# Full-height attention products, and expert outputs combined by indirect transfers

### What does this kernel compute?

```python
def moe_swiglu(h, w_router, w_gate, w_up, w_down):
    ...
    top_v, top_i = lax.top_k(logits, TOP_K)
    gates = jax.nn.softmax(top_v, axis=-1)
    combine = jnp.sum(jax.nn.one_hot(top_i, N_EXPERTS, dtype=jnp.float32) * gates[..., None], axis=1)
    out = jnp.zeros_like(t)
    for e in range(N_EXPERTS):
        ye = swiglu(t, w_gate[e], w_up[e], w_down[e])
        out = out + combine[:, e:e + 1].astype(t.dtype) * ye
```

```python
        s = jnp.einsum('bqhcd,bkhcd->bhcqk', qi, kk).astype(jnp.float32) * scale
        ...
        a = p[:, :, 0] - lam * p[:, :, 1]
        outs.append(jnp.einsum('bhqk,bkhd->bqhd', a.astype(v.dtype), vv))
```

### What was edited?

The differential keys are kept in `kb_pad`, one copy for each (head, half), in which all rows but its own 32 are zero; the score product then takes all 128 rows of the queries. The meta tile is computed with 128 query rows (16 meta and 112 real tokens, whose results are not used). In the expert stage ScalarE copies y to `y_rows`, GpSimd stores that to a scratch tensor in DRAM, and after the last expert four indirect transfers fetch each token's two rows; VectorE multiplies them by the gates and adds them to `acc`. The scatter products, the transposes of `pick`, the splitting of y and the additions in the loop are gone.

```diff
-            nq = TOKENS[qt][1] - TOKENS[qt][0]
+            nq = P
...
-                        at = B_QK * (2 * (h % 2) + i)
-                        r = slice(at, at + B_QK)
-                        ql, kr = q_b[r, h // 2, t0:t1], k_b[r, h // 2, k0:k1]
+                        ql, kr = q_b[:, h // 2, t0:t1], kb_pad[:, 4 * (h // 2) + 2 * (h % 2) + i, k0:k1]
...
+                if name[:2] == "kb":
+                    dst = [(slice(B_QK * i, B_QK * i + B_QK), kb_pad[:, 4 * int(name[2]) + i, t0:T]) for i in range(4)]
+                    dve.wait_ge(keys_zeroed, l + 1)
...
+                G.memset(kb_pad[:, :, :], 0.0).then_inc(keys_zeroed, 1)
+                pool.wait_ge(keys_zeroed, l + 1)
...
-            def scatter(i, ago=0):
...
-                        pe.matmul(ps[b][:, :], slots, y_hi[:, cols], start=True, stop=False)
-                        pe.matmul(ps[b][:, :], slots, y_lo[:, cols], start=False, stop=True).then_inc(
-                            bank_full[b], 1)
...
-                    if s == 0 and scatter_last:
-                        scatter(i, 1)
...
-                        o = reopen("pt")
-                        for t in range(2):
-                            ins = pe.transpose(o[:, t * P:(t + 1) * P], pick[:, t, :], ident)
-                        ends(ins, "pt")
...
-                    nc.scalar.copy(y_hi[:, half * WIDE:(half + 1) * WIDE], ps[b][:, :]).then_inc(y_rounded, 1)
+                    nc.scalar.copy(y_rows[:, half * WIDE:(half + 1) * WIDE], ps[b][:, :]).then_inc(bank_drained[b], 1)
...
-            def split_y(i, ago=0):
...
-            def add_outputs(i, ago=0):
...
-                        V.scalar_tensor_tensor(a, ps[b][:, :], gate_now[:, t:t + 1], a, ALU.mult,
-                                               ALU.add).then_inc(bank_drained[b], 1)
...
+            for t in range(2):
+                a = acc[:, t, :]
+                for j, g in ((t, rt[:, 6 + t:7 + t]), (2 + t, rt[:, 8 + t:9 + t])):
+                    dve.wait_ge(row_taken[j], 16)
+                    ins = V.scalar_tensor_tensor(a, taken_rows[:, j, :], g, a, ALU.mult, ALU.add)
+                    if j < 2:
+                        ins.then_inc(first_added, 1)
+                        dve.wait_ge(first_added, t + 1)
+                ins.then_inc(out_ready, 1)
...
+            def store_y(i):
+                for half in range(2):
+                    b, n = expert_job(f"y{half}", i)
+                    pool.wait_ge(bank_drained[b], n)
+                pool.dma_start(y_dram[bass.ds(i * CAP, CAP), :], y_rows[:, :]).then_inc(y_stored, 16)
+
+            def take_rows(rounds):
+                pool.wait_ge(y_stored, 16 * rounds)
+                pool.wait_ge(rows_known, 1)
+                for j in (0, 2, 1, 3):
+                    pool.indirect_dma_start(taken_rows[:, j, :], None, y_dram[0:rounds * CAP, :],
+                                            bass.IndirectOffsetOnAxis(ap=row_u[:, j:j + 1], axis=0)).then_inc(
+                                                row_taken[j], 16)
```

More of the change, by code:

```diff
@@ L124, in key_tiles, with query_rows @@
     return [REAL0, REAL1] if group == "A" else [META, REAL0, REAL1]
+def query_rows(qt):
+    t0 = TOKENS[qt][0]
+    return t0, t0 + P
 def bias_column(qt):
@@ L345 @@
     if _s == 1:
-        EXPERT_JOBS += [("pt", 7), ("y0", 4), ("y1", 5)]
-EXPERT_JOBS += [("te0", 7), ("te1", 6), (f"tr{_last}", 7), ("sc00", 1), ("sc01", 3), ("sc10", 6), ("sc11", 4)]
+        EXPERT_JOBS += [("y0", 4), ("y1", 5)]
+EXPERT_JOBS += [("te0", 7), ("te1", 6), (f"tr{_last}", 7)]
 EXPERT_USES = [sum(b == x for _, x in EXPERT_JOBS) for b in range(8)]
@@ L354, in build @@
 def build(nc, x, meta_tokens, bias_table, onehot, mask_row, consts, params, w_in, w_out, w_gate, w_up, w_down,
-          e_gate, e_up, e_down, out, dist_dram):
+          e_gate, e_up, e_down, out, dist_dram, y_dram):
     bank_of, bank_uses = plan_banks()
@@ L397, in build @@
         h_lo = place("h_lo", [P, KT, T], sum(sizes[:3]), F32R)
+        kb_pad = place("kb_pad", [P, 8, T], split_at + 2 * SLOTS * UNIT + (KT + 4) * T)
         k_pad = place("k_pad", [P, 4, T], split_at + 2 * SLOTS * UNIT + KT * T)
@@ L438, in build @@
         q_b = part([P, 2, T])
-        k_b = part([P, 2, T])
         v_all = part([P, 3, 2 * HD + B_HEADS * B_V])
@@ L477, in build @@
         logits_t = part([P, SEQ])
-        pick_t = place("pick_t", [P, SEQ], arena_base + arena_at[0], F32R)
-        arena_at[0] += SEQ
         silu = part([P, WIDE])
         hid = part([P, WIDE])
[L483 to L486, removed]
+        y_rows = part([P, D])
         route = part([P, 3, 2 * (ROUNDS + 1)])
         cur = part([P, 2, 2])
-        gate_now = part([P, 2])
         lg = part([P, 2, N_EXPERTS])
@@ L496, in build @@
         rt = part([P, 16])
+        row_no = part([P, 2, N_EXPERTS])
+        beyond = part([P, 2, N_EXPERTS])
+        chosen = part([P, 4, N_EXPERTS])
+        row_of = part([P, 4])
         assert sum(sizes[:4]) + arena_at[0] <= hid_end
@@ L505, in build @@
         most = sb("most", [P, 2], I32)
+        row_u = sb("row_u", [P, 4], U32)
+        taken_rows = ring[:, 0:2, :].rearrange("p a (b d) -> p (a b) d", d=D)
         ps = [ctx.enter_context(nc.psum_tensor(f"bank{b}", [P, 512], F32)) for b in range(8)]
@@ L542, in build @@
         zeros_set = sem("zeros_set")
+        keys_zeroed = sem("keys_zeroed")
         count_ready = sem("count_ready")
         pick_ready = sem("pick_ready")
-        gates_taken = sem("gates_taken")
-        y_rounded = sem("y_rounded")
+        rows_known = sem("rows_known")
+        y_copied = sem("y_copied")
+        y_stored = sem("y_stored")
+        row_taken = [sem(f"row_taken{j}") for j in range(4)]
+        first_added = sem("first_added")
+        out_ready = sem("out_ready")
         unit_rounded = sem("unit_rounded")
@@ L625, in unit_weights @@
             return ring[:, (n // 2) % RING, (n % 2) * UNIT:(n % 2 + 1) * UNIT]
-        def acc_done(i):
-            b, n = expert_job("sc11", i)
-            return bank_drained[b], n
         def unit_free(n, i):
@@ L710, in _ @@
                         stream_expert(p * N_EXPERTS + e, e, False)
-                sp.wait_ge(*acc_done(ROUNDS - 1))
-            sp.wait_ge(*acc_done(N_EXPERTS - 1))
             for t in range(2):
+                sp.wait_ge(out_ready, t + 1)
                 sp.dma_start(out[0, t * P:(t + 1) * P, :], acc[:, t, :]).then_inc(out_stored, 16)
@@ L845, in scores_of @@
                 g, qt, h = u
-                t0, t1 = TOKENS[qt]
+                t0, t1 = query_rows(qt)
                 kts = key_tiles(g, qt)
@@ L874, in output_of @@
                     k0, k1 = TOKENS[kt]
-                    cols = P if nq == P else k1 - k0
+                    cols = P
                     ins = pe.transpose(o[0:cols, kt * P:kt * P + nq], pr[0:nq, at:at + cols],
@@ L1105, in _, with expert @@
                 drained(pe, ("te", half))
-            def scatter(i, ago=0):
-                for name in ("pt", "y0", "y1"):
-                    b, n = expert_job(name, i, before=ago * EXPERT_USES[EXPERT_JOB[name][0]])
-                    pe.wait_ge(bank_drained[b], n)
-                for t in range(2):
[L1113 to L1119, removed]
-                        pe.matmul(ps[b][:, :], slots, y_hi[:, cols], start=True, stop=False)
-                        pe.matmul(ps[b][:, :], slots, y_lo[:, cols], start=False, stop=True).then_inc(
-                            bank_full[b], 1)
-            def expert(i, scatter_last):
+            def expert(i):
                 def reopen(name):
@@ L1194, in expert @@
                     into("up", s)
-                    if s == 1:
-                        o = reopen("pt")
-                        for t in range(2):
-                            ins = pe.transpose(o[:, t * P:(t + 1) * P], pick[:, t, :], ident)
-                        ends(ins, "pt")
                     if s == EXP_STEPS - 1:
@@ L1214, in expert @@
                     read_out(f"te{half}")
-            expert(0, False)
+            expert(0)
             with pe.Fori(1, N_EXPERTS) as e:
-                expert(e, True)
-            scatter(N_EXPERTS - 1)
+                expert(e)
             pe.wait_ge(count_ready, 1)
@@ L1223, in _ @@
                 with pe.Fori(N_EXPERTS, ROUNDS) as i:
-                    expert(i, False)
-                    scatter(i)
+                    expert(i)
         @block.scalar
@@ L1370, in _ @@
                     if fin and fin[0] == "B":
-                        nq = TOKENS[fin[1]][1] - TOKENS[fin[1]][0]
+                        nq = P
                         m = gs.index(fin)
@@ L1410, in _, with copy_y @@
                             square_of(l + 1, 0, 2 * s + 1)
-            def round_y(i, ago=0):
+            def copy_y(i, ago=0):
                 for half in range(2):
@@ L1462, in expert @@
                     if n == SLOTS - 1 and copy_last:
-                        round_y(i, 1)
```

(67 more changed lines are left out.)

### What does the profiler show before the change?

The page is one execution under the profiler, slowest core; times in us unless marked ns, Lnnn a source line. Parts: engine busy times, 40 slices in busy tenths (PEclk is TensorE's granted clock), DMA queues, the critical chain, the costliest instruction groups (busy, mean ns, idle before and its releaser), DMA issues.

```text
span 1575.3 us, 23681 instructions
## 1 busy us (share of the span) xinstructions
PE 1509.4 (96%) x8204; PEld 1289.7 (82%) x8204; DVE 1213.4 (77%) x1562; ACT 1009.9 (64%) x1339; POOL 51.6 (3%) x67
## 2 busy tenths in 40 slices
PE   6998899999898899999999999999999999999997
PEld 5986799999887778878888888888888887888886
DVE  5646455444757488989989989889989898988996
ACT  4445344433445468777778767777777877776874
POOL 0050000000032000000000000000000000000000
PEclk9986999999998999999999999999999999999999
DMA  9510255555321499989989989999999998998960
GB/s 308 177 54 1 80 162 186 170 162 178 108 81 55 162 354 359 376 313 366 366 315 363 376 320 356 366 339 342 362 350 338 361 371 315 359 373 311 367 240 28
DMA packets 207593, 416.26 MB, mean 264 GB/s; under 512 B 6496, under 2 KB 63000, under 8 KB 207528
## 3 DMA queue, kind: packets, MB, share of 16 engines
q1 hardware_dynamic: 206544, 412.18, 74.1%
q0 software_dynamic: 432, 1.69, 0.3%
q10 hardware_dynamic: 552, 1.53, 0.3%
HBM read 414.31 MB, written 1.07 MB: 264 GB/s over the span
## 4 chain that ended last, share of the span: by engine, by line
PE 86%; DVE 7%; issue 3%; ACT 3%; DMA 0%; DVEq 0%; SPq 0%; ACTq 0%
PE bank L1155 12%; PE bank L1153 12%; PE bank L1154 12%; PE bank L1180 6%; PE bank L1182 6%; PE bank L1181 6%; PE bank L748 5%; PE bank L746 5%; PE bank L747 5%; PE bank L1096 2%; PE bank L1165 1%; PE bank L894 1%; PE bank L970 1%; PE bank L858 1%; PE bank L973 1%
## 5 line engine op out<-in xcount | busy, mean ns | idle before, releaser
L1741 DVE TENSOR_TENSOR w_lo<-ring,w_hi 128x1024 fp32r<-128x1024 f32 x672 | 796.7, 1221 | 104.7 <-ACT w_hi L1428 94.7
L1428 ACT CAST w_hi<-ring 128x1024 fp32r<-128x1024 f32 x672 | 700.4, 1053 | 211.0 <-PE bank L1155 109.3
L1153 PE MATMUL bank<-w_hi,te_hi 128*128 128x512 f32 x896 | 353.5, 395 | 1.7 <-DVE arena L1788 1.7
L1155 PE MATMUL bank<-w_hi,te_lo 128*128 128x512 f32 x896 | 349.9, 391 | 0.0
L1154 PE MATMUL bank<-w_lo,te_hi 128*128 128x512 f32 x896 | 349.0, 390 | 0.0
L1518 DVE TENSOR_TENSOR t_lo<-ring,t_hi 128x1024 fp32r<-128x1024 f32 (+1 forms) x103 | 121.8, 1202 | 107.3 <-ACT t_hi L1256 107.3
L1155 PEld LDWEIGHTS bank<-w_hi,te_lo 128*128 128x128 f32 x896 | 168.2, 188 | 35.9
L1153 PEld LDWEIGHTS bank<-w_hi,te_hi 128*128 128x128 f32 x896 | 168.3, 188 | 35.6 <-issue 1.8
L1154 PEld LDWEIGHTS bank<-w_lo,te_hi 128*128 128x128 f32 x896 | 168.4, 188 | 34.3
L1180 PE MATMUL bank<-w_hi,hid_hi 128*128 128x512 f32 x448 | 179.8, 401 | 2.3 <-DVE hid_lo L1870 2.3
L1182 PE MATMUL bank<-w_hi,hid_lo 128*128 128x512 f32 x448 | 176.9, 395 | 0.0
(11 more groups left out here) (223 smaller groups left out, 1877.9 us busy)
## 6 DMA issues: line engine op xcount, KB each, us to landing
ring<-in_w_exp_gate SPq DMA_DIRECT2D x112, 1024.0 KB, 6.4
ring<-in_w_exp_up SPq DMA_DIRECT2D x112, 1024.0 KB, 6.8
ring<-in_w_exp_down SPq DMA_DIRECT2D x112, 1024.0 KB, 6.7
ring<-in_w_in SPq DMA_DIRECT2D x14, 1024.0 KB, 8.8
ring<-in_w_ffn_gate SPq DMA_DIRECT2D x11, 1024.0 KB, 5.4
ring<-in_w_ffn_up SPq DMA_DIRECT2D x11, 1024.0 KB, 5.3
ring<-in_w_out SPq DMA_DIRECT2D x8, 1024.0 KB, 5.2
ring<-in_w_ffn_down SPq DMA_DIRECT2D x8, 1024.0 KB, 5.3
```

What stands on the lines that cost most here:

```text
L1153: pe.matmul(o[:, :], te_hi[:, k, :], hi[:, cols], start=k == 0, stop=False)
L1155: ins = pe.matmul(o[:, :], te_lo[:, k, :], hi[:, cols], start=False, stop=k == KT - 1)
L1428: nc.scalar.copy(w_hi[:, n % SLOTS, :], unit_weights(n)).then_inc(unit_rounded, 1)
L1741: V.tensor_tensor(w_lo[:, n % SLOTS, :], unit_weights(n), w_hi[:, n % SLOTS, :].bitcast(F32), ALU.subtract).then_inc(unit_split, 1)
```

### How long did it take before?

| | before |
|---|---|
| median of 3 runs | 1578.41 us (1577.32 to 1581.94) |
| the profiled execution's own time | 1577.15 us |
| span of its profile | 1575.3 us |
| TensorE busy | 1509.4 us (96%) |
| VectorE busy | 1213.4 us (77%) |
| ScalarE busy | 1009.9 us (64%) |
| GpSimd busy | 51.6 us (3%) |
| mean granted TensorE clock | 0.975 |
| GB/s in most slices of the expert stage | 311 to 376 |
| store of 18.7 KB by GpSimd's queue, issue to landing | 4.5 us |
| store of 512 KB by SyncE's queue, issue to landing | 4.6 us |

### What happened to the run time?

Change in run time: -0.88%.

The changed kernel takes 1564.80 us (median, 1564.12 to 1565.88), the kernel before 1579.17 us beside it (1577.32 to 1581.94). The ratio is 0.9912 with a 95% interval of 0.9900 to 0.9925: 14 us less.

What follows compares the result with a forecast made beforehand. TensorE was taken to set the pace in the expert stage. From 1578.4 us, minus 15 for the expert stage, plus 11 behind the last expert, minus 6 in attention, gave about 1568 us, range 1556 to 1580.

Steps and rivals of the forecast that it cites:

- The stream: Expert stage: scatter products, transposes and waits removed, some 2.2 us per expert, about 15 us over seven experts, all on the path.
- its 5 us of relief: Expert stage: VectorE loses some 5 us of work per expert, which it did not need because TensorE sets the pace.
- The end: Behind the last expert: store to DRAM, four gathers, one add and output store in a row, ending near 1586, 11 us given back.
- Store and gathers: Behind the last expert: GpSimd's store to DRAM estimated at 5 to 6 us, four indirect gathers of 512 KB at 7 to 9.
- one add and the same 6.3 us of store: Behind the last gather: one addition of 1.4 us, then the output's store, as long as before at 6.3 us.
- The prediction's way to a slower kernel: Clock stays as it is; store and gathers by software queue cost 22 us instead of 11, about 1585 us; chance of slower 0.09.
- the mechanism as feared: Attention: full clock could give back up to 15 us, but several falls may only move, so 6 us counted.
- The stretches at half clock: Attention, behind 16-row meta units and 32-row products: some 45 us run at about half clock.
- both engines busy 70 to 80%: Attention's half-clock stretches: VectorE and ScalarE are busy 70 to 80%, which limits what a full clock gives back.
- Small terms: Zeroing kb_pad (about 2 us on GpSimd) and six more small VectorE operations per layer, under TensorE's projections: under 1 us.

### Why was the prediction right, and where it was not?

**The main cause.** The kernel gained because the scatter and its additions left the expert stream: the seven experts behind the first became 2.49 us shorter each, 17.4 us in all (879.4 us between the first and the last copy of y became 862.0, and were 862.0 again with the expert part alone). The new end behind the last expert takes 8.2 us of it back. The rest, 3.7 us in the two profiles and 5.2 us by the medians, comes from a higher granted clock in attention, which goes with the zero-padded keys. The direction and the time (1568 forecast, range 1556 to 1580, measured 1564.8) held.

**The stream: about right in size, with one step wrong.** The prediction took TensorE as the only pace and put 2.2 us on each expert; measured are 2.49. Putting eight products back alone into the changed kernel cost 1.81 us per expert, so TensorE's stream does set the pace. The step that failed is that VectorE "did not need" its 5 us of relief. Putting seven VectorE operations of about the same length back, and no products, cost 20.5 us in the whole time. TensorE stood still for 1.8 us in each of seven experts, because `w_lo` came late; five of them lost 2.4 to 2.5 us and two lost 4.0, in which the clock fell to half behind the standstill (2.87 us in the mean, 882.1 us between the copies). The kernel before had the products and the VectorE work and lost 2.49: the costs lie over each other, not one behind the other. So the work on VectorE alone costs as much as the whole gain of the stream. That taking the products alone out of the kernel before would have gained nothing is what this suggests; it was not run, and the operations put back touch SBUF alone and took 4.3 us in their burst where those of before took 4.0. VectorE's mean busy share of 90% (217.5 of 240 us), and no product that waited for `w_lo`, hid that VectorE was a second bound, met in a burst.

**The end: mis-sized, 11 us forecast and 8.2 measured.** Store and gathers were estimated at 12 to 15 us and took about 14 with the first three additions under way (1544.1 to the start of the last addition near 1558.1). The term that was mis-sized is "one add and the same 6.3 us of store": only 3.0 us of output store were left behind the last addition, because each half of the output now has a wait of its own and the first was sent while the second was being added. The prediction's way to a slower kernel set 22 us "of store and gathers" against 11; its 11 was what the whole end gives back, not the 12 to 15 us of store and gathers. By the fit of the Trainium skill (DMA: Bandwidth & Descriptors, "Anatomy of one DMA — SWDGE (gpsimd) path"), 2.0 us plus bytes over 436 GB/s, a store of 512 KB would take an estimated 3.2 us; here it took 4.2 from the record of its issue to the next one's start, and the measured number counts.

**Attention: the mechanism as feared, the size about right.** The prediction counted 6 us where up to 15 looked possible, since the falls of the clock might only move. In the two profiles attention gave 3.4 us, by the medians about 5. Two of its readings were off. The stretches at half clock were about 50 us and not 45: the granted clock was 0.74 over 93 to 165 us and 0.89 over 470 to 530 us. And both engines busy 70 to 80% is true of 130 to 140 us alone; in 100 to 105 us ScalarE was busy 30%, in 500 to 510 us VectorE 51% and ScalarE 34%.

In 100 to 105 us the clock went from 0.50 to 1.00 while VectorE was busy 4.93 of 5 us. With the meta tile's full rows alone the clock rose in 100 to 120 us from 0.70 to 0.91 and fell in 120 to 160 us from 0.74 and 0.66 to 0.62 and 0.53; that kernel took 2.8 us more. The padded keys alone gave 3.5 us, and taking them out of the changed kernel cost 6.2 us. That the padding raises the clock is shown both ways, and in every execution of these four kernels: the kernel before had a mean clock of 0.969 to 0.977 (26 executions) and 0.979 to 0.985 with the padded keys (8), the changed kernel 0.978 to 0.979 (4) and 0.967 to 0.970 without them (5). Over 93 to 165 us the profiles have 0.83 to 0.91 in the four kernels with padded keys and 0.74 in all four with 32-row keys. What in the product brings it about is open.

**Why the parts do not add up.** Alone the padded keys, the full meta tile and the expert part gave 3.5, -2.8 and 6.8 us, together 14.4 (13.2 when taken from the median of the same 26 executions of the kernel before). The kernels with 32-row keys vary in themselves. Of 26 executions of the kernel before, 13 had a mean clock of 0.973 to 0.977 (1575.2 to 1577.9 us) and 13 had 0.969 to 0.971 (1578.1 to 1582.6 us). The profile that the prediction was read from had 0.975, with a clock of 0.89 at 490 to 500 us; four kernels with 32-row keys were profiled, and in the three that are not the kernel before it was 0.50 there, at unchanged instructions. All four kernels with padded keys that were profiled show 0.84 to 0.94 at that place. So the kernel before was read at its better half. In the expert part alone, three of four executions took 1571.0 to 1571.7 us and one, at the highest mean clock of the four, 1567.3; if these are the same two courses, the expert part gave 7.9 us in the one and 9.4 in the other, and the 6.8 is in part the draw of four executions. With one execution in the faster course this is not shown. The Trainium skill (TensorE: Matmul & The Clock Gate, "What's actually happening") says that one kernel starts with a different number of products at the lower clock from run to run; the 26 executions show such a spread too, in their mean clock, and in the profiles it lies in the middle of the kernel. Its table there gives the lower level to an idle TensorE. Here the measurement differs: with the keys of the changed kernel back at 32 rows, TensorE is busy 2.46 of 3.00 us in 481 to 484 us at 1.00, and 10.00 of 10.00 us in 490 to 500 us at 0.50, where each product also takes longer.

Small terms: clearing `kb_pad` (1.93 us on GpSimd) and the extra writes of the keys show no wait on the path, as forecast. One layer's part of attention moves by about 1 us between executions of the same instructions (layer 0 ended at 420.87 us before and at 419.96 us with the expert part alone), so the split between the layers is no finer than that.

### What carries over to other kernels?

Before work is taken off the busiest engine, count what the next engine does in the same stretch, in bursts and not as a mean: with a lead of four units of 1.22 us, a burst of 4.3 us stopped an engine whose longest wait had been 0.3 us. To find out whether two costs add up, put each back alone. A gain of a few microseconds in a stretch at half clock should be read from many executions with their mean clock beside them, since one profile shows one of the kernel's possible courses.

### What did the runs show of the hardware that was not expected?

- A zero-padded product of 128 rows costs TensorE next to no time over one of 32 rows: over the same mix of shapes the fastest, median and slowest differential product are 176, 392 and 822 ns with padded keys and 171, 385 and 817 ns with 32 rows (the clock differs in part). The Trainium skill says the same (TensorE: Matmul & The Clock Gate, "Why this matters for your kernels": one product with K=32 takes the time of K=128), and the trace agrees within 5 to 7 ns.
- TensorE can be busy without a gap by the records and still be granted 0.50 (10.00 of 10.00 us at 490 to 500 us with 32-row keys). What it did there: scores of 32 rows, transposes, products with 64 columns and the pooling's 272-column products.
- In a stage that otherwise runs at full clock, a standstill of 1.8 us was followed by a fall of the clock in two of seven experts (0.66 over 945 to 950 us) and by none in the other five.
- Four indirect gathers of 512 KB, each from 128 rows of 4 KB, are issued 1.25 to 1.33 us apart by GpSimd and land about 5.6 us after their issue; the first addition starts 4.4 us behind the first issue.
- The same program falls into two groups of mean clock in half of its executions each (13 and 13 of 26), 2.5 us apart by their medians (1576.71 and 1579.22 us). Of nine more on another occasion seven were of the first group.
